# A diffusion backbone on eight cores: the modulation products of layers 1 to 3 move from TensorE to VectorE

## The edit

For layers 1 to 3 DVE multiplies each weight chunk by the chunk's column of `scond_f` (float32) and adds it to a float32 tile `ada_t` of 128 x 512, half a group (256 columns) at a time: one scaled copy and seven scalar_tensor_tensor operations, each waiting for the one before. TensorE then makes four float32 products of the tile's 128 x 128 quarters with a column of ones. In `ADA_SUM` the halves of a group are summed behind tiles i - 6 and i - 4 of the first product, where TensorE uses the group behind tile i; the halves of groups 8 to 11 are summed behind the last `hidden`. Weight slots are freed by DVE's sums, and the loads are ordered by them. Layer 0 stays as it was, but for a copy of `scond`.

```diff
+        ada_t = xn_t + rs_t
...
+        ADA_SUM = [{} for _ in range(depth)]
+        for l in range(depth):
+            for i, at in ADA_FF1[l].items():
+                for p in range(2):
+                    ADA_SUM[l][i - 6 + 2 * p] = (*at, p)
...
+                if i in ADA_SUM[l]:
+                    assign_sum(*ADA_SUM[l][i])
             for i in range(8):
                 assign(("ff2", l, i))
             for kg in range(4):
+                if l + 1 < depth:
+                    for p in range(2):
+                        assign_sum(l + 1, 8 + kg, p)
...
-                return w_ada[l, rest[0] * 2 + p], KC, p_ada.pre(ADA_N[l, rest[0]])
+                return w_ada[l, rest[0] * 2 + p], KC, d_as.pre(AS_N[l, rest[0], p] + 7) if l else p_ada.pre(ADA_N[l, rest[0]])
...
             def ada(l, ng):
+                if l:
+                    ps = tile(("ada", l, ng), d_mod.pre(ADA_N[l, ng]))
+                    q.wait_ge(d_as.pre(AS_N[l, ng, 1] + 7))
+                    for n4 in range(4):
+                        m = mm(ps[:, n4:n4 + 1], ada_t[ng % 4][:, n4 * 128:(n4 + 1) * 128], ones_f[:, 0:1])
+                    m.then_inc(p_ada.sem, 1)
+                    return
                 ada_mm(("ada", l, ng), tile(("ada", l, ng), d_mod.pre(ADA_N[l, ng]))[:, 0:4], p_ada)
...
+            def ada_sum(al, ng, p):
+
+                wv, ld = weight("ada", al, ng, p)
+                q.wait_ge(ld)
+                dst = ada_t[ng % 4][:, p * 256:(p + 1) * 256]
+                if ng % 4 < 2:
+                    q.wait_ge(a_u.at(al - 1, 31))
+                if ng > 3:
+                    q.wait_ge(p_ada.pre(ADA_N[al, ng - 4]))
+                copy(dst, wv[:, 0, :], scond_f[:, 0:1]).then_inc(d_as.sem, 1)
+                for kc in range(1, KC):
+                    q.wait_ge(d_as.pre(AS_N[al, ng, p] + kc - 1))
+                    stt(dst, wv[:, kc, :], scond_f[:, kc:kc + 1], dst, ALU.mult, ALU.add).then_inc(d_as.sem, 1)
...
                 for i in range(5, 64):
                     hidden(i)
+                    if i in ADA_SUM[l]:
+                        ada_sum(*ADA_SUM[l][i])
                     if i in ADA_FF1[l]:
                         ada(*ADA_FF1[l][i])
                 if l + 1 < depth:
                     ada_AB(l + 1, 0, d_mod.pre(ADA_N[l + 1, 3]))
+                if l + 1 < depth:
+                    for ng in range(8, 12):
+                        for p in range(2):
+                            ada_sum(l + 1, ng, p)
```

More of the change, by code:

```diff
@@ L216, in build_program @@
         rd = sb("rd", [128, 8])
+        scond_f = sb("scond_f", [128, KC])
         hss = sb("hss", [128, NT, 4])
@@ L315, in build_program @@
         d_mod = sig("d_mod")
+        d_as = sig("d_as")
         d_AB = sig("d_AB", per=2, head=1)
@@ L422, in build_program @@
         ADA_N = {}
+        ADA_SUM = [{} for _ in range(depth)]
[3 more added lines that the diff above has]
+                    ADA_SUM[l][i - 6 + 2 * p] = (*at, p)
+        AS_N = {}
+        for l in range(depth):
+            for key in [ADA_SUM[l][i] for i in sorted(ADA_SUM[l])] + [(*at, p) for at in ADA_FF2[l].values() for p in range(2)]:
+                AS_N[key] = 8 * len(AS_N)
         ORDER, BANK = [], {}
@@ L452, in assign_ada, with assign_sum @@
             ADA_N[l, ng] = len(ADA_N)
-            assign(("ada", l, ng), ("ada", l, ng, 0), ("ada", l, ng, 1))
+            assign(("ada", l, ng), *((("ada", l, ng, p) for p in range(2)) if l == 0 else ()))
+        def assign_sum(l, ng, p):
+            ORDER.append((("as", l, ng, p), (("ada", l, ng, p),)))
         for i in range(16):
@@ L737, in _ @@
                 if i % 4 == 3:
-                    q.wait_ge(a_sc.pre(0))
+                    q.wait_ge(a_sc.pre(1))
                     ada(0, i // 4)
@@ L969, in _ @@
             q.wait_ge(cond_ld.pre(0))
-            act(scond[:], cond_sb[:], AF.Silu).then_inc(a_sc.sem, 1)
+            act(scond_f[:], cond_sb[:], AF.Silu).then_inc(a_sc.sem, 1)
+            q.wait_ge(a_sc.pre(0))
+            copy(scond[:], scond_f[:]).then_inc(a_sc.sem, 1)
             for t in range(NT):
```

## The computation

```python
def trunk_layer(x, cond, ...):
    mod = (silu(cond) @ w_ada + b_ada)[:, None, :]      # w_ada: 1024 x 6144
    sh1, sc1, gt1, sh2, sc2, gt2 = split(mod, 6)
    u = rmsnorm(x, g_norm1) * (1 + sc1) + sh1
    # ... projection, three branches, merged ...
    x = x + gt1 * (merged @ w_out)
    u2 = rmsnorm(x, g_norm2) * (1 + sc2) + sh2
    x = x + gt2 * (square(relu(u2 @ w_ff1)) @ w_ff2)
    return x
```

## Where the time went without the edit

| | |
|---|---|
| time, median of 3 runs | 2260.96 us (2260.34 to 2261.91) |
| profiled execution | 2256.15 us |
| its span, slowest of 8 cores | 2254.6 us (2240.9 to 2254.6) |
| PE busy | 2123.4 us (94%) |
| DVE busy | 1004.1 us (45%) |
| ACT busy | 757.7 us (34%) |
| POOL busy | 220.3 us (10%) |
| chain that ended last | PE 82%, DVE 6%, DMA 4%, issue 4% |

### Profiler output for the unedited kernel

One profiled execution on the slowest core, in us unless ns is written; L12 is line 12 of the kernel. 1 busy time (PEld: TensorE's weight loads), 2 busy tenths in 40 slices (PEclk: granted clock), 3 DMA queues, 4 the chain that ended last, 5 costly groups with the idle time before them and its releaser, 6 DMA issues.

```text
span 2254.6 us, 35464 instructions; the slowest of 8 cores (2240.9 to 2254.6 us)
## 1 busy us (share of the span) xinstructions
PE 2123.4 (94%) x12226; PEld 1048.5 (47%) x12452; DVE 1004.1 (45%) x2036; ACT 757.7 (34%) x1511; POOL 220.3 (10%) x420
## 2 busy tenths in 40 slices
PE   3798998999999999999999899899999999999998
PEld 3454453444455444444445444344445544444445
DVE  0377664321138785421136767432023877542113
ACT  0544423430235432531044452343023543253102
POOL 1010110111101000011101100011110100000100
PEclk7899999999999999999999999999999999999999
DMA  9437695788626544499823844468862564435601
GB/s 192 76 109 146 121 170 99 117 145 145 114 66 134 111 81 88 69 157 155 137 51 96 168 87 86 72 108 141 151 120 55 131 125 75 75 54 88 103 20 75
DMA packets 74796, 243.14 MB, mean 108 GB/s; under 512 B 10112, under 2 KB 11648, under 8 KB 74624
## 3 DMA queue, kind: packets, MB, share of 16 engines
q0 software_dynamic: 59904, 213.02, 53.9%
q1 hardware_dynamic: 14720, 27.85, 4.1%
HBM read 422.31 MB, written 12.65 MB: 193 GB/s over the span
## 4 chain that ended last, share of the span: by engine, by line
PE 82%; DVE 6%; DMA 4%; issue 4%; ACT 2%; SPq 1%; DVEq 0%; ACTq 0%
PE psum L596 82%; DMA s_cin<-cinit 3%; DVE s_C L1110 3%; DMA s_arena<-x 1%; DVE s_ftile L1110 1%; ACT s_u_fm L885 1%; DVE s_arena L1117 0%; ACT s_Cout L885 0%; DVE s_C L1113 0%; SPq L1519 0%; DVE s_x_fm L1113 0%; DVE s_arena L1110 0%; ACT s_ftile L885 0%; ACT s_Cd_bf L885 0%; DVEq L93 0%
## 5 line engine op out<-in xcount | busy, mean ns | idle before, releaser
L596 PE MATMUL psum<-s_u_fm,s_wslot 128*128 128x512 bf16 x4239 | 986.9, 383 | 31.7 <-ACT s_u_fm L885 25.5
L596 PEld LDWEIGHTS psum<-s_u_fm,s_wslot 128*128 128x128 bf16 x4352 | 421.8, 99 | 516.4 <-issue 46.9
L596 PE MATMUL psum<-s_arena,s_wslot 128*128 128x512 bf16 x1998 | 476.3, 380 | 11.3 <-DVE s_arena L1110 8.1
L596 PEld LDWEIGHTS psum<-s_arena,s_wslot 128*128 128x128 bf16 x2048 | 199.6, 98 | 250.0 <-issue 15.6
L1113 DVE SCALAR_TENSOR_TENSOR s_x_fm<-psum,s_modfm,s_x_fm 128x512 f32<-128x512 f32 x128 | 96.0, 750 | 423.1 <-PE psum L596 423.0
L885 ACT ACTIVATE s_ftile<-psum 128x512 f32<-128x512 f32 x224 | 133.7, 597 | 362.2 <-PE psum L596 354.2
L885 ACT ACTIVATE s_tmpb<-psum 128x512 bf16<-128x512 f32 x256 | 152.1, 596 | 281.7 <-PE psum L596 280.5
L596 PE MATMUL psum<-s_wslot,s_u_fm 128*128 128x512 bf16 x996 | 229.2, 379 | 1.5
L885 ACT ACTIVATE s_arena<-psum 128x512 bf16<-128x512 f32 (+1 forms) x180 | 105.6, 594 | 209.5 <-PE psum L596 208.5
L885 ACT ACTIVATE s_ftile<-s_x_fm 128x512 bf16<-128x512 f32 x108 | 64.3, 621 | 316.9 <-DVE s_x_fm L1113 316.9
L596 PEld LDWEIGHTS psum<-s_wslot,s_u_fm 128*128 128x128 bf16 x1024 | 98.2, 98 | 108.3
(11 more groups left out here) (125 smaller groups left out, 1719.6 us busy)
## 6 DMA issues: line engine op xcount, KB each, us to landing
s_wslot<-w_in POOLq DMA_DIRECT2D x104, 512.0 KB, 8.2
s_wslot<-w_ff POOLq DMA_DIRECT2D x104, 512.0 KB, 7.0
s_wslot<-w_ada POOLq DMA_DIRECT2D x96, 512.0 KB, 9.9
s_wslot<-poolm POOLq DMA_DIRECT2D x36, 512.0 KB, 4.6
s_wslot<-w_branch POOLq DMA_DIRECT2D x24, 512.0 KB, 9.5
s_arena<-w_ff POOLq DMA_DIRECT2D x24, 512.0 KB, 13.8
s_cin<-cinit SPq DMA_DIRECT2D x32, 258.0 KB, 13.9
c_out<-s_Cout SPq DMA_DIRECT2D x32, 258.0 KB, 8.5
```

What stands on the lines that cost most here:

```text
L596: return t_.matmul(out, lhsT=lhsT, rhs=rhs, start=start, stop=stop)
```

## On the chip

The edit cost 1.8% of the run time.

The changed kernel took 2301.69 us (median of 4 runs, 2297.79 to 2303.47), the kernel before 2260.65 us: a ratio of 1.0183, 95% interval 1.0167 to 1.0199, so 41 us or 1.8% slower. The profiled execution took 2303.47 us, its slowest core (core 6) 2301.9 us; the same core took 2254.6 us in the trace of before. Medians are of all executions of a kernel; ratios and intervals leave out those in which one die of the chip, or both, ran at a lower clock.

The account below looks back on a forecast made before the run. TensorE was taken as the limit in the feed-forward of layers 0 to 2. Terms of 16 + 10 + 9 + 5 = 40 us, lowered to 35 us, gave 2296 us, between 2270 and 2322; slower by over 0.2% had 0.85.

Parts of the forecast that it names:

- The chain's length: DVE's dependent sums: about 0.48 us each, the next about 0.1 us later, so half a group takes 4.5 us.
- The regular groups: Feed-forward of layers 0 to 2: TensorE waits 0.9 us for DVE's sums at each of 18 groups, 16 us.
- The first group of a layer: It starts late, is ready at 415.3 but wanted at 411.83: TensorE waits 3.5 us, three times, 10 us.
- The last group: The last two groups stand four tiles apart; there DVE falls about 3 us behind, 9 us in all.
- The float32 products: Four make eight loads on TensorE, about 1.0 us against 0.81 us taken away: +5 us over 36 groups.
- The 5 us that the forecast took off its sum: From 40 us to 35 us, since half a group 0.4 us shorter would end the regular waits.
- The eight halves behind the last tile: Their sums on DVE, 36 us, fit before the first sum of the second projection.
- the other side: One-column float32 products cost half, a dependent sum 0.45 us: nothing waits, 14 us saved, 2247 us; faster by over 0.2%: 0.08.

## Looking back

### Why the prediction of a slower kernel was right, and which of its terms were not

**The main cause.** The change made the kernel 41 us slower because TensorE, which sets the time of the feed-forward, reaches the place of a modulation group before DVE's chain of dependent sums has ended, and stands there 24 times: eight groups in each of three layers. On core 6, the slowest of the profiled execution, these waits are 26.9 us of idle time, 24 x 0.23 = 5.5 us because the products in flight run out before each of them, and 12.7 us of a lower clock behind four of them: 45.1 us in all. The stretches that hold them grew by 45.5 us: from its first tile to the second product, the feed-forward's first product took 113.45 us in each layer before (core 1, whose record is complete) and 127.56, 128.03 and 127.77 us after, and behind layer 1's the low clock cost 2.48 us more. (The whole span of core 6 grew by 47.3 us between the two profiled executions, 6 us more than the medians: the execution of before lay 4.5 us below its median, that of after 1.8 us above.) Two runs show that the waits, with the clock behind them, are the loss to within some 2 us, the half-width of their intervals. With the sums begun nine or ten tiles ahead instead of six, and all sums and products kept, the kernel took 2258.44 us (0.9999 of the kernel before, 0.9989 to 1.0009). With the places kept and the chain cut to four of eight chunks it took 2257.28 us (0.9995, 0.9984 to 1.0006).

**The chain's length: right.** The forecast was 4.5 us for half a group, from a sum of 0.48 us and 0.1 us between a sum and the one that needs it. Measured: 4.38 us, a sum of 484 ns, and 0.10 us from its end to the start of the next (one every 0.59 us).

**The regular groups: right, about 15 us for 16 forecast.** A group's first half is summed two tiles behind the place of the group before, and two halves with two squares between them take 9.4 us (forecast 9.85); eight tiles take 13.8. The forecast wait was 0.9 us. Measured on core 6 were 0.5 us at thirteen of the eighteen, 0.85 at four, in whose chains DVE stopped once for 0.46 us, and 0.78 at one; why DVE stopped is not shown. Together they are 10.7 us, and 18 x 0.23 = 4.1 us for the products that run out before them. The forecast said that a half 0.4 us shorter would end these waits; it came 0.1 us shorter, the squares a little too, and the wait was 0.5 us instead of 0.9.

**The first group of a layer: its wait right, its aftermath missed.** Forecast 3.5 us three times, 10 us; measured 3.16, 2.97 and 3.60 us, with three times 0.23 us 10.4 us. Not forecast was the clock. After each of these standstills on core 6, the group and the 64 products behind it ran partly at the lower of the two levels: in layer 0 the group at a granted clock of 0.50, and the products in 16.29 us instead of 13.97, with a mean of 0.88. That costs 3.1, 3.3 and 3.0 us, 9.4 us in all; in layer 1 the 2.16 us wait at the last group lost the clock too, for another 3.3 us. With fourteen idle products in the first wait the clock stayed at 1.00 and the 64 products took 13.97 us, with DVE's work unchanged (1259.3 us against 1259.0), so it was the standstill, and not DVE's load, that cost the clock. The kernel took 2294.71 us (1.0159 of before, 1.0139 to 1.0179, against 1.0183, 1.0167 to 1.0199): the trace shows the gain at these places, the time alone does not settle its size. The page TensorE: Matmul & The Clock Gate of the Trainium skill, section What's actually happening, says that the throttled state is the default and that activity releases it; here the clock of 0.50 behind a standstill, and of 1.00 with idle products in its place, agree with it.

**The last group: 7 us for 9 forecast.** It stands four tiles behind the one before, so DVE has two halves to sum in half the usual time; forecast were 3 us in each layer, measured 2.16 us of idle time, and 0.23 us. A half is 0.1 us shorter than forecast, and two squares between the halves take 0.67 us, not 0.85.

**The float32 products: the size was off.** The forecast was that four of them take 1.0 us, eight loads at 0.13 us, where the 32 old products took 0.81, and it counted 5 us more over 36 groups (its own figures give 7 to 9). Where nothing is waited for they take 0.81 us as well: nothing lost. The 0.13 us is right as the busy time of a load (18.9 us over 144 of them in the run with the early sums); but TensorE's time from tile to tile is 0.10 us for each of the eight pairs of load and product, since loads overlap products: the first load starts 0.21 us before the group's first product (423.86 and 424.07), under the last product of the tile. The conclusion drawn from the term holds: TensorE gained nothing from giving 32 products to DVE. The float32 type is why. With the last sum written in bfloat16, four products took 0.11 us, 0.03 us each as the 32 old ones (0.81/32), and with the early sums the kernel took 2234.30 us, 0.9893 of the kernel before (0.9870 to 0.9915). So of the 29 us that the old products held, 24 could be won, once nothing waited, by the type of the tile alone. Float32 makes two pairs of each product and each pair about four times as long; which part of a pair costs that, the load or the product, no run separates. The page TensorE: Matmul & The Clock Gate of the Trainium skill, section Weight-path perf modes, says that the fast weight load is on for 128 weights whose type is not float32. The loads recorded here agree: 192 ns on the mean for a float32 one, 97 for a bfloat16 one.

**The sum.** 40 us by terms, 35 us as forecast, 41 us measured. That the number came so near is in part luck, since two errors cancel: 5 us for the products and 2 us for the last groups too much, and a term that the prediction did not have, the clock, 8 to 13 us by core, too little. The 5 us that the forecast took off its sum, in case a shorter half ended the regular waits, did not go: those waits cost 15 us. The eight halves behind the last tile, said to fit, did: the second product's groups have no such wait. Neither condition of the other side came: a dependent sum starts every 0.59 us and not 0.45, and four float32 products take 0.81 us; half of the 1.0 us that the prediction took would have saved 11 us, not 14.

### What to carry to other kernels

Work moved off the bottleneck engine is free only if its result is there when the bottleneck reaches the place that needs it. What counts is the latency of the chain against the lead in tiles, not the helper's busy share: DVE at 55% cost 41 us here, and with three or four tiles more of lead, and the same 1259 us of work on DVE, it cost nothing. Count a standstill of the matrix engine with the clock that follows it. And before handing products to another engine, count what stays with the first, in its type: here four float32 products, which are eight pairs of load and product, cost as much as 32 bfloat16 ones.

### What the runs showed of the hardware

- Whether a standstill loses the clock is not settled by its length alone. On all eight cores of the changed kernel each of the 24 waits of 2.96 to 3.60 us at a first group was followed by 64 products that took 15.5 to 16.8 us instead of 13.97. In 20 of them the group itself was slow too, and the loss was 2.9 to 3.4 us; in four (layer 1 on cores 1, 2 and 4, layer 2 on core 7) the group still ran at full clock or nearly so, and the loss was 1.7 us. Of the 24 waits of 2.16 us five lost the clock (layer 1 on cores 0, 3, 5 and 6, layer 2 on core 7); of the waits of 0.86 us or less none did. In all, this cost a core between 7.9 us (core 4) and 13.0 us (core 3).
- A DVE sum that waits for the one before starts about 0.10 us after its end (one every 0.59 us at 484 ns); of two squares of 0.42 us that don't need each other, the second starts 0.33 us after the first (two in 0.75 us).
- A pair of weight load and one-column product costs TensorE about four times as much in float32 as in bfloat16: eight float32 pairs, which are four products, took 0.81 us; 32 bfloat16 pairs took 0.81 us and four took 0.11.
